# Layer 1's distance penalty: chunk offsets in the exponential's bias, the diagonal's bend in 62 extra contraction rows

**Trace summary.** How to read it: one execution, slowest core, us unless ns; L and a number is a source line. 1 busy time by engine, 2 the same in 40 slices (tenths; PEclk the granted TensorE clock), 3 DMA queues, 4 the chain that set the end, 5 groups by cost and what they waited for, 6 DMA issues and landing times.

```text
span 3982.4 us, 83660 instructions; the slowest of 8 cores (3971.4 to 3982.4 us)
## 1 busy us (share of the span) xinstructions
PE 3881.6 (97%) x29693; PEld 2181.3 (55%) x29693; DVE 1653.5 (42%) x3204; ACT 2175.0 (55%) x4016; POOL 237.5 (6%) x455
## 2 busy tenths in 40 slices
PE   6999999999999999999999999999999999999998
PEld 2565444447767675444446554444576776644445
DVE  4444423235443545325344443232455435552313
ACT  4999312127878886214259973121388897941211
POOL 0000001010000000010000001000100000001100
PEclk9999999999999999999999999999999999999999
DMA  4200444441110011547441015444310101036643
GB/s 111 36 15 18 70 69 83 74 65 18 19 18 11 11 23 28 119 82 156 75 99 48 15 23 88 67 87 67 55 19 10 18 10 21 13 61 102 127 76 72
DMA packets 67407, 217.05 MB, mean 55 GB/s; under 512 B 9184, under 2 KB 11744, under 8 KB 64320
## 3 DMA queue, kind: packets, MB, share of 16 engines
q0 software_dynamic: 57136, 171.31, 26.4%
q1 hardware_dynamic: 9584, 38.30, 2.8%
q10 hardware_dynamic: 288, 2.10, 0.2%
HBM read 364.86 MB, written 16.78 MB: 96 GB/s over the span
## 4 chain that ended last, share of the span: by engine, by line
PE 91%; DVE 3%; ACT 2%; issue 2%; DMA 1%; DVEq 0%; ACTq 0%; POOLq 0%
PE ps L1218 30%; PE ps L1233 13%; PE ps L1334 7%; PE ps L1181 6%; PE ps L1266 5%; PE ps L1310 3%; PE ps L1193 3%; PE ps L1308 3%; PE ps L1365 3%; PE ps L1165 3%; PE ps L1284 3%; PE ps L1347 2%; PE ps L1250 2%; PE ps L1045 1%; PE ps L1113 1%
## 5 line engine op out<-in xcount | busy, mean ns | idle before, releaser
L1218 PE MATMUL ps<-sb 128*128 128x512 bf16 x5632 | 1230.2, 380 | 8.8 <-DMA sb<-wflat 8.8
L1558 ACT ACTIVATE sb<-ps 128x512 bf16<-128x512 f32 x1760 | 947.2, 604 | 169.8 <-PE ps L1310 58.3
L1218 PEld LDWEIGHTS ps<-sb 128*128 128x128 bf16 x5632 | 551.2, 98 | 674.2 <-issue 15.0
L1526 ACT ACTIVATE sb<-ps 128x512 f32<-128x512 f32 x352 | 209.5, 597 | 861.4 <-PE ps L1218 861.1
L1334 PE MATMUL ps<-sb 128*128 128x129 bf16 x5280 | 587.7, 219 | 0.0
L1515 ACT ACTIVATE sb<-ps 128x512 bf16<-128x512 f32 x1024 | 537.5, 611 | 31.9 <-PE ps L1181 25.5
L1334 PEld LDWEIGHTS ps<-sb 128*128 128x128 bf16 x5280 | 435.7, 97 | 209.7 <-issue 0.2
L1747 DVE TENSOR_TENSOR sb<-sb,ps 128x512 f32<-128x512 f32 (+1 forms) x456 | 308.8, 678 | 557.0 <-PE ps L1233 300.7
L1789 DVE TENSOR_TENSOR sb<-sb,ps 128x512 bf16<-128x512 f32 x352 | 241.8, 687 | 705.1 <-PE ps L1218 668.2
L1233 PE MATMUL ps<-sb 128*128 128x512 bf16 x2464 | 533.0, 379 | 0.0
L1455 ACT ACTIVATE sb<-sb 128x512 bf16<-128x512 f32 (+3 forms) x328 | 197.0, 616 | 548.3 <-DVE sb L1747 543.1
(11 more groups left out here) (109 smaller groups left out, 3566.1 us busy)
## 6 DMA issues: line engine op xcount, KB each, us to landing
sb<-wflat POOLq DMA_DIRECT2D x214, 512.0 KB, 5.5
sb<-wflat POOLq DMA_DIRECT2D x133, 352.0 KB, 5.2
sb<-xT SPq DMA_DIRECT2D x18, 1024.0 KB, 8.8
outT<-sb SPq DMA_DIRECT2D x28, 512.0 KB, 6.6
sb<-wflat POOLq DMA_DIRECT2D x16, 256.0 KB, 5.4
sb<-wflat POOLq DMA_DIRECT2D x8, 384.0 KB, 5.9
sb<-xT ACTq DMA_DIRECT2D x2, 1024.0 KB, 12.7
outT<-sb SPq DMA_DIRECT2D x8, 256.0 KB, 2.5
```

Source lines behind the costliest of these rows:

```text
L1218: ins = pe.e.matmul(k.PS(b), w[:, which * 1024 + kc * 128: which * 1024 + (kc + 1) * 128], k.HNap(kc, c * 512, (c + 1) * 512), start=kc == ...
L1558: act.e.activation(out=k.pt1[:, (t % 6) * 512:(t % 6 + 1) * 512], in_=k.PS(k.banks.of[key]), func=AF.Exp, scale=1.0).then_inc(k.p_ready.h, ...
```

**Old kernel.**

- median of 3 runs: 3993.54 us (3993.06 to 4118.43)
- profiled execution, its own time: 3984.0 us
- its span, slowest core (all cores): 3982.4 us (3971.4 to 3982.4)
- TensorE busy: 3881.6 us, 97% of the span, 29693 matmuls
- ScalarE busy: 2175.0 us, 55%
- VectorE busy: 1653.5 us, 42%
- GpSimd busy: 237.5 us, 6%
- TensorE on the chain that ended last: 91%
- granted TensorE clock, all cores: 0.995 to 0.997

**Reference program.**

```python
def block(args):
    qblk, start = args
    qpos = start + jnp.arange(Q_BLOCK)
    dist = jnp.abs(qpos[:, None] - kpos[None, :]).astype(jnp.float32)
    bias = -slopes[:, None, None] * dist[None]
    s = jnp.einsum('bqhmd,bkhmd->mbhqk', qblk, k).astype(jnp.float32) * scale + bias[None, None]
    p = jax.nn.softmax(s, axis=-1)
    a = (p[0] - lam * p[1]).astype(v.dtype)
    return jnp.einsum('bhqk,bkhe->bqhe', a, v)
```

**Modification.** The penalty is told from the middle of a 512-token chunk with two rows (66 in all). Its slope goes into the scale of the exponential (and its inverse into the queries' scale), and the distance between chunk middles, a constant for each head and chunk distance, into the exponential's bias. In the diagonal block, the remaining 62 rows bend the slope: the left 64 columns use `kn` with all 128 rows, the right 64 `kp` with all 128, and a matmul of 2 columns with the identity mends what 62 rows leave over. The extra rows are the same for all heads: they are copied once per sequence from one table in on-chip memory into both buffers of queries and keys, where each head had its own before.

```diff
 def pe_s1(pe, k, s, t):
-    pe.wait_ge(k.kext_in[bs], (s, h))
+    pe.wait_ge(k.kext_in[bs], s)
...
+    def part(keys, rows, lo, hi, start):
+        return pe.e.matmul(k.PS(b, lo, hi), keys[0:rows], q[0:rows, q0 + lo:q0 + hi], start=start, stop=True, skip_group_check=True)
+
     if r < 0:
-        ins = pe.e.matmul(k.PS(b), kp, q[0:68, q0:q0 + 512], start=True, stop=True, skip_group_check=True)
+        ins = part(kp, 66, 0, 512, True)
     elif r > 3:
-        ins = pe.e.matmul(k.PS(b), kn, q[0:68, q0:q0 + 512], start=True, stop=True, skip_group_check=True)
+        ins = part(kn, 66, 0, 512, True)
     else:
-        lo, hi = 128 * r, 128 * (r + 1)
-        pe.wait_ge(k.cd_in, s)
+        lo, mid, hi = 128 * r, 128 * r + 64, 128 * (r + 1)
         if r > 0:
-            pe.e.matmul(k.PS(b, 0, lo), kn, q[0:68, q0:q0 + lo], start=True, stop=True, skip_group_check=True)
-        pe.e.matmul(k.PS(b, lo, hi), kp, q[0:68, q0 + lo:q0 + hi], start=r == 0, stop=True, skip_group_check=True)
-        ins = pe.e.matmul(k.PS(b, lo, hi), k.ident, k.cd[:, h * 128:(h + 1) * 128], start=False, stop=True, skip_group_check=True)
+            part(kn, 66, 0, lo, True)
+        part(kn, 128, lo, mid, r == 0)
+        part(kp, 128, mid, hi, False)
+        ins = pe.e.matmul(k.PS(b, mid - 1, mid + 1), k.ident, k.fix, start=False, stop=True, skip_group_check=True)
         if r < 3:
-            ins = pe.e.matmul(k.PS(b, hi, 512), kp, q[0:68, q0 + hi:q0 + 512], start=False, stop=True, skip_group_check=True)
+            ins = part(kp, 66, hi, 512, False)
...
 def act_q1(act, k, s, h, c):
-    act.e.activation(out=k.qa[bs][0][0:64, cols], in_=k.PS(b, 0, 512, 0, 64), func=AF.Copy, scale=0.125)
+    act.e.activation(out=k.qa[bs][0][0:64, cols], in_=k.PS(b, 0, 512, 0, 64), func=AF.Copy, scale=0.125 * 2 ** (h + 1))
...
 def act_s1(act, k, s, t):
+    h, c, j = k.t1[t][0:3]
+    far = 4 * h + abs(c - j // 4)
...
-    act.e.activation(out=k.pt1[:, (t % 6) * 512:(t % 6 + 1) * 512], in_=k.PS(k.banks.of[key]), func=AF.Exp, scale=1.0).then_inc(
+    act.e.activation(out=k.pt1[:, (t % 6) * 512:(t % 6 + 1) * 512], in_=k.PS(k.banks.of[key]), func=AF.Exp, scale=2.0 ** -(h + 1),
+                     bias=k.cst("far")[:, far:far + 1]).then_inc(
         k.p_ready.h, k.p_ready.mark(key))
...
 def dve_rest1(dve, k, s, h, c, part):
+    if h == 0 and c == 0:
+        dve.wait_ge(k.kext_in[0], s)
+        dve.wait_ge(k.kext_in[1], s)
...
-def pool_kext(pool, k, s, h):
-    ko = k.clay["kext"][0]
-    bs = h % 2
-    if h >= 2:
-        pool.wait_ge(k.scores_full, (s, "lasttile", h - 2))
-    else:
-        pool.wait_ge(k.bank_full, (s, "d0", 3, NCH - 1))
-    for sgn, dst in ((0, k.kp), (1, k.kn)):
-        b = h * 8 + sgn * 4
-        for m in range(2):
-            pool.e.dma_start(out=dst[bs][m][64:68, :], in_=k.cflat[b:b + 4, ko:ko + S]).then_inc(
-                k.kext_in[bs].h, k.kext_in[bs].mark((s, h) if sgn and m else (s, h, sgn, m)))
+def pool_ext(pool, k, s):
+    off, n = k.clay["ext"]
     pool.wait_ge(k.bank_full, (s, 0, "gu", 0, 4, 0, 0))
+    pool.e.dma_start(out=k.ext[64:128, :], in_=k.cflat[64:128, off:off + n]).then_inc(k.ext_in.h, k.ext_in.mark(s))
...
+def sp_ext(sp, k, s):
+
+    def rows(dst, i):
+        return dict(out=dst[64:128, :].rearrange("p (a b) -> p a b", b=512),
+                    in_=k.ext[64:128, i * 512:(i + 1) * 512].unsqueeze(1).to_broadcast([64, 4, 512]))
+
+    sp.wait_ge(k.ext_in, s)
+    for bs in range(2):
+        for m in range(2):
+            sp.e.dma_start(**rows(k.qa[bs][m], 0)).then_inc(k.qext_in.h, k.qext_in.mark(s if bs and m else (s, bs, m)))
+    sp.wait_ge(k.bank_full, (s, "d0", 3, NCH - 1))
+    for bs in range(2):
+        for i, dst in ((1, k.kp), (2, k.kn)):
+            for m in range(2):
+                sp.e.dma_start(**rows(dst[bs][m], i)).then_inc(
+                    k.kext_in[bs].h, k.kext_in[bs].mark(s if i == 2 and m else (s, bs, i, m)))
```

More of the change, by code:

```diff
@@ L130, in const_catalog @@
         add(nm, 64, lambda nm=nm: np.broadcast_to(inp[nm][0][None, :], (128, 64)))
+    add("fix", 2, lambda: -2.0 * (np.arange(128)[:, None] == np.array([62, 65])))
+    add("far", 32, lambda: np.broadcast_to(-(2.0 ** -np.arange(1.0, 9.0))[:, None] * 512.0 * np.arange(4), (128, 8, 4)).reshape(128, 32))
     add("ident", 128, lambda: np.eye(128, dtype=np.float32))
@@ L142, in const_catalog, with ext @@
     add("rope", S, rope)
[L143 to L159, removed]
-                b = h * 8 + sgn * 4
[L161 to L169, removed]
+    def ext():
+        x = np.arange(512)
+        b = x % 128
+        i = np.arange(62)[:, None]
+        t = np.zeros((3, 64, 512), np.float32)
+        t[0, 0] = x - 256
+        t[0, 1] = 1.0
+        t[0, 2:] = np.where(b[None, :] < 64, np.maximum(b[None, :] - i, 0), np.maximum(66 + i - b[None, :], 0))
+        t[1, 0] = -1.0
+        t[1, 1] = x - 256
+        t[1, 2:] = -2.0 * (b[None, :] == 66 + i)
+        t[2, 0] = 1.0
+        t[2, 1] = 256 - x
+        t[2, 2:] = -2.0 * (b[None, :] == i)
+        return np.concatenate([np.zeros((64, 1536), np.float32), t.transpose(1, 0, 2).reshape(64, 1536)])
+    add("ext", 1536, ext)
     def band():
@@ L837, in __init__ @@
         self.qext_in = sig("qext_in", 16)
-        self.cd_in = sig("cd_in", 16)
+        self.ext_in = sig("ext_in", 16)
         self.kext_in = [sig("kext_in%d" % i, 16) for i in range(2)]
@@ L870, in layout @@
         self.lamt = put(8, F32)
-        self.gsub = put(128, F32)
+        self.gsub = self.cst("subln_g")
+        self.fix = put(2, BF16)
         self.rec = put(8, F32)
@@ L905, in layout @@
         self.vh, self.pt1 = a[8:10], a[10]
-        a = area(48 * KB, [(S, BF16)] * 4 + [(8 * 128, BF16), (2 * 512, BF16), (3 * S, BF16), (512, F32), (512, F32), (258, F32)])
+        a = area(48 * KB, [(S, BF16)] * 4 + [(2 * 512, BF16), (3 * S, BF16), (512, F32), (512, F32), (258, F32)])
         self.qa = [a[0:2], a[2:4]]
-        self.cd, self.ost1, self.otr = a[4:7]
-        self.od, self.stg = a[7:9], a[9]
+        self.ost1, self.otr = a[4:6]
+        self.od, self.stg = a[6:8], a[8]
+        self.ext = area(64 * KB, [(3 * 512, BF16)])[0]
     def turns(self):
@@ L1303, in pe_s1 @@
     q = k.qa[bs][m]
-    kp = k.kp[bs][m][0:68, j * 128:(j + 1) * 128]
-    kn = k.kn[bs][m][0:68, j * 128:(j + 1) * 128]
+    kp = k.kp[bs][m][:, j * 128:(j + 1) * 128]
+    kn = k.kn[bs][m][:, j * 128:(j + 1) * 128]
     q0 = c * 512
+    def part(keys, rows, lo, hi, start):
+        return pe.e.matmul(k.PS(b, lo, hi), keys[0:rows], q[0:rows, q0 + lo:q0 + hi], start=start, stop=True, skip_group_check=True)
     if r < 0:
-        ins = pe.e.matmul(k.PS(b), kp, q[0:68, q0:q0 + 512], start=True, stop=True, skip_group_check=True)
+        ins = part(kp, 66, 0, 512, True)
     elif r > 3:
-        ins = pe.e.matmul(k.PS(b), kn, q[0:68, q0:q0 + 512], start=True, stop=True, skip_group_check=True)
+        ins = part(kn, 66, 0, 512, True)
     else:
-        lo, hi = 128 * r, 128 * (r + 1)
-        pe.wait_ge(k.cd_in, s)
+        lo, mid, hi = 128 * r, 128 * r + 64, 128 * (r + 1)
         if r > 0:
-            pe.e.matmul(k.PS(b, 0, lo), kn, q[0:68, q0:q0 + lo], start=True, stop=True, skip_group_check=True)
-        pe.e.matmul(k.PS(b, lo, hi), kp, q[0:68, q0 + lo:q0 + hi], start=r == 0, stop=True, skip_group_check=True)
-        ins = pe.e.matmul(k.PS(b, lo, hi), k.ident, k.cd[:, h * 128:(h + 1) * 128], start=False, stop=True, skip_group_check=True)
+            part(kn, 66, 0, lo, True)
+        part(kn, 128, lo, mid, r == 0)
+        part(kp, 128, mid, hi, False)
+        ins = pe.e.matmul(k.PS(b, mid - 1, mid + 1), k.ident, k.fix, start=False, stop=True, skip_group_check=True)
         if r < 3:
-            ins = pe.e.matmul(k.PS(b, hi, 512), kp, q[0:68, q0 + hi:q0 + 512], start=False, stop=True, skip_group_check=True)
+            ins = part(kp, 66, hi, 512, False)
     ins.then_inc(k.scores_full.h, k.scores_full.mark(key))
@@ L1537, in act_q1 @@
     b = k.banks.of[key]
-    act.e.activation(out=k.qa[bs][0][0:64, cols], in_=k.PS(b, 0, 512, 0, 64), func=AF.Copy, scale=0.125)
-    act.e.activation(out=k.qa[bs][1][0:64, cols], in_=k.PS(b, 0, 512, 64, 128), func=AF.Copy, scale=0.125).then_inc(
+    act.e.activation(out=k.qa[bs][0][0:64, cols], in_=k.PS(b, 0, 512, 0, 64), func=AF.Copy, scale=0.125 * 2 ** (h + 1))
+    act.e.activation(out=k.qa[bs][1][0:64, cols], in_=k.PS(b, 0, 512, 64, 128), func=AF.Copy, scale=0.125 * 2 ** (h + 1)).then_inc(
         k.act_out.h, k.act_out.mark(key))
@@ L1616, in dve_setup @@
     dve.e.tensor_copy(out=k.ident, in_=k.cst("ident"))
-    dve.e.tensor_scalar(k.gsub, k.cst("subln_g"), 1.0 - lam_init, None, ALU.mult)
+    dve.e.tensor_copy(out=k.fix, in_=k.cst("fix"))
+    dve.e.tensor_scalar(k.gsub, k.gsub, 1.0 - lam_init, None, ALU.mult)
     for i, (a, b) in enumerate((("diff_lambda_q1", "diff_lambda_k1"), ("diff_lambda_q2", "diff_lambda_k2"))):
@@ L1983, in pool_band @@
```

(25 more changed lines are left out.)

**Outcome.** New time over old: 1.0074, so slower.

The changed kernel takes 1.0074 of the time of the kernel before (95% interval 1.0058 to 1.009): it is slower by about 30 us. Its median is 4025.34 us. The median core of die 1, at a granted clock of 0.997 before and 0.996 after, went from 3974.6 to 4002.9 us, +28.3 us.

A forecast was written before the change was run, and what follows sets the result against it. The prediction took TensorE to bound layer 1's attention: 0.03 us less on each of 512 diagonal tiles, about 14 us, of which it took 11, with the row copies hidden. It predicted 3982 us, range 3970 to 3999 us.

The forecast's parts named there:

- the exponential has its scale and an offset per partition in the instruction that it already is: Layer 1's attention, off the diagonal: scale and offset add no instruction to the exponential, so nothing moves on TensorE there.
- TensorE sets the time: Layer 1's attention: TensorE is the limit, busy 97.97 of 100 us from 1200 to 1300 us, ScalarE 88.88.
- The diagonal: 512 diagonal tiles in layer 1's attention: block falls from 0.12 to 0.09 us, about 14 us, of which 11 taken.
- what it took off that: Diagonal tiles: gain cut from about 14 to 11 us for the fix-up's weight load and waits for ScalarE.
- The doubt about the matmul of 2 columns: Diagonal tiles: the fix-up is narrower than anything shown, and its weight load may cost more than 0.03 us.
- The copies of the rows: Before layer 1's first diagonal tile: first four key copies, 20 to 40 us one after another, should hide when overlapped.
- The forecast's way to a slower kernel: Layer 1: head 0 waits some 10 us per sequence for copies, and the fix-up costs 0.06 us: 4010 us.

**Why the prediction was wrong, point by point.**

**The main cause.** The change gives layer 1's exponential a per-partition bias, a second operand in on-chip memory, and this makes each of 1760 exponentials about 99 ns longer (604 to 703 ns; 0.490 to 0.578 us from start to start in an unbroken run). With this operand added alone to the kernel before, the kernel took 1.0091 of its time, about 36 us more. The saving on the diagonal, put in alone, gave back 0.28%, about 11 us. The whole change measured 1.0074.

**The step that failed: "the exponential has its scale and an offset per partition in the instruction that it already is".** This took it for free since no instruction is added. The instruction stays one, but the duration of one was not asked for. The trace of the kernel before held the number: among ScalarE's groups of 128x512 (listed by line and shape), two have a `ps,sb` input, logarithms with a bias column, and take 694 and 692 ns for one, against 593 to 611 ns for those with `ps` alone.

```profile
L1526 ACT ACTIVATE sb<-ps 128x512 f32<-128x512 f32 x352 | 209.5, 597 | 861.4 <-PE ps L1218 861.1
...
L1466 ACT ACTIVATE sb<-ps,sb 128x512 f32<-128x512 f32 x39 | 27.1, 694 | 2.6 <-PE ps L1027 2.0
```

The Trainium skill, page "ScalarE: Activation LUTs", section "What ACT_TABLE_LOAD costs", says that each `[128,1]` pointer operand of an activation adds about 93 ns. The trace agrees: 98 and 99 ns on the mean of one, 88 ns from start to start.

**"TensorE sets the time": right on average, and not enough.** The prediction read a window in which TensorE was busy 97.97 and ScalarE 88.88 of 100 us. 88 ns on the 150 exponentials among its 173 instructions is about 13 us, more than the 11 us that were free there; in the changed kernel ScalarE was busy 97.14 of the same 100 us and TensorE 96.77. And it was not the tightest: in the last head, with no projections of a next head between its tiles, ScalarE was busy 72.71 of 77 us before the change. That head lost 7.7 of the 14 us that a sequence lost, and the seven heads before it 6.1 us together. With the operand added alone to the kernel before, ScalarE's busy time on these exponentials grew from 947.2 to 1084.2 us, 68.5 us a sequence; 18.3 us of that reached the end, and the rest went into its idle time.

**The diagonal: right, and sized right, in part by luck.** The forecast was 0.03 us for each of the three narrow matmuls, 0.09 instead of 0.12 us for the block, and 11 us in all. With this part alone in the kernel before, each matmul started 0.03 us after the other, and the kernel took 0.9972 of its time, 11 us less (5 to 18 us by the interval). But 0.03 us over 512 tiles is 15.4 us, not the 14 us of the forecast, and what it took off that had no number behind it; the two stretches got shorter by 9.6 us together. The doubt about the matmul of 2 columns was not needed; its own weight load did not hold it up.

**The copies of the rows: right.** They landed in a median of 10.9 us each, TensorE waited for none of them before the first diagonal tiles, and the changed kernel without the bias, which has all of them, took 0.9979 of the time before. The forecast's way to a slower kernel, that head 0 waits for these copies and that the fix-up costs 0.06 us, named a time of 4010 us; neither happened, and the kernel was slower for the reason that the forecast had ruled out in a clause.

**What to carry to other kernels.**

An operand added to an instruction is not free because the instruction count stays: look in the profile for the same operation at the same size with and without the operand, and multiply the difference by the count. Then hold the new duration against the room of that engine in the tightest part (a last head or tile, where the work that is put between runs out), not against its share of a window in the middle. A per-partition bias on the exponential costs up to 0.09 us each where ScalarE has no room, and should save more than that there; leave it off where it is zero, which gave back 0.29% here with the same values.

**What the runs showed of the hardware that was not expected.**

- A matmul of 2 columns with a weight load of 128 columns of its own, between matmuls of 64 columns that have theirs, took 0.03 us from start to start (1293.31 to 1293.34), no more than those of 64 columns. The Trainium skill, page "TensorE: Matmul & The Clock Gate", section "Back-to-back issue gap", gives one floor of about 25 ns for 1 to 64 columns. The trace agrees within its 0.01 us steps.
- In a full stream exponentials overlap by more with the operand than without. In head 7 on core 4 (before from 1463 to 1546 us, after from 1471 to 1562 us) one takes 751 ns instead of 627 ns, while from start to start it is 578 instead of 490 ns. So the duration of one overstates what the operand costs in a stream: 124 ns there and 99 ns over the whole kernel, against 88 ns.

```profile
L1558 ACT ACTIVATE sb<-ps 128x512 bf16<-128x512 f32 x120 | 63.0, 627 | 3.6 <-PE ps L1308 1.3 <-PE ps L1319 0.8 <-PE ps L1310 0.4
...
L1559 ACT ACTIVATE sb<-ps,sb 128x512 bf16<-128x512 f32 x122 | 74.1, 751 | 1.2 <-PE ps L1304 0.8 <-PE ps L1316 0.2
```
